# Attention values with the value heads stationary, two heads in the two column halves, and the attention output kept by dimension

**Trace summary.** One profiled execution on the slowest core, in us unless ns is written; L12 is line 12 of the kernel. 1 busy time (PEld: TensorE's weight loads), 2 busy tenths in 40 slices (PEclk: granted clock), 3 DMA queues, 4 the chain that ended last, 5 costly groups with the idle time before them and its releaser, 6 DMA issues. The chain is left out here.

```text
span 1465.2 us, 20845 instructions
## 1 busy us (share of the span) xinstructions
PE 1433.7 (98%) x7108; PEld 1157.5 (79%) x7108; DVE 1237.3 (84%) x1244; ACT 1000.1 (68%) x851; POOL 319.9 (22%) x153
## 2 busy tenths in 40 slices
PE   8999999799999999999999999999999999999997
PEld 7887778676888888888888888888888888888885
DVE  6666654588999999999999999999999999999994
ACT  6435662345777777777777777777777777777773
POOL 2455261110211111111111122221111111111111
PEclk9999999889999999999999999999999999999999
DMA  7102005196999999999999999999999999999991
GB/s 277 59 0 116 1 1 201 55 360 262 397 383 379 373 376 381 378 378 381 379 373 377 372 374 383 379 377 378 371 375 375 375 376 377 377 379 379 378 350 34
DMA packets 89042, 450.34 MB, mean 307 GB/s; under 512 B 9025, under 2 KB 10065, under 8 KB 56241
## 3 DMA queue, kind: packets, MB, share of 16 engines
q1 hardware_dynamic: 81008, 421.84, 74.1%
q0 software_dynamic: 7392, 25.96, 7.7%
q10 hardware_dynamic: 608, 2.11, 0.4%
HBM read 433.09 MB, written 16.78 MB: 307 GB/s over the span
## 5 line engine op out<-in xcount | busy, mean ns | idle before, releaser
L1258 DVE TENSOR_TENSOR w_lo<-w,w_hi 128x2048 fp32r<-128x2048 f32 x384 | 858.1, 2279 | 0.1
L734 ACT ACTIVATE w_hi<-w 128x2048 fp32r<-128x2048 f32 x384 | 713.9, 1908 | 86.0 <-PE ps L1620 85.4
L1620 PE MATMUL ps<-w_hi,x_hi 128*128 128x512 f32 x1040 | 296.4, 407 | 3.1 <-DVE x_lo L1268 2.3
L1620 PE MATMUL ps<-w_lo,x_hi 128*128 128x512 f32 x1040 | 282.0, 393 | 0.0
L1620 PE MATMUL ps<-w_hi,x_lo 128*128 128x512 f32 x1040 | 280.6, 391 | 0.0
L538 POOL DMA_INDIRECT out<-y_tok,s_idx x32 | 176.0, 5501 | 452.3 <-POOLq L537 452.3
L1620 PEld LDWEIGHTS ps<-w_lo,x_hi 128*128 128x128 f32 x1040 | 197.1, 189 | 42.8
L1620 PEld LDWEIGHTS ps<-w_hi,x_lo 128*128 128x128 f32 x1040 | 196.1, 189 | 42.2
L1620 PEld LDWEIGHTS ps<-w_hi,x_hi 128*128 128x128 f32 x1040 | 186.8, 190 | 49.0 <-issue 13.1
L1620 PE MATMUL ps<-w_hi,act_hi 128*128 128x512 f32 x496 | 154.9, 393 | 1.5 <-issue 1.5
L1620 PE MATMUL ps<-w_hi,act_lo 128*128 128x512 f32 x496 | 154.5, 393 | 0.0
(11 more groups left out here) (258 smaller groups left out, 1416.0 us busy)
## 6 DMA issues: line engine op xcount, KB each, us to landing
w<-in_w SPq DMA_DIRECT2D x384, 1024.0 KB, 7.9
raw<-in_w_in SPq DMA_DIRECT2D x8, 1024.0 KB, 8.8
raw<-in_w_out SPq DMA_DIRECT2D x1, 4096.0 KB, 13.8
acc<-in_x SPq DMA_DIRECT2D x4, 512.0 KB, 4.9
hf_rows<-hf ACTq DMA_DIRECT2D x4, 512.0 KB, 2.8
out<-acc SPq DMA_DIRECT2D x4, 512.0 KB, 3.0
raw<-in_w_in SPq DMA_DIRECT2D x2, 512.0 KB, 7.9
x_tok<-hf_rows,g_idx POOLq DMA_INDIRECT x34, 8.5
```

The costliest lines, as they stand in the source:

```text
L734: act.activation(w_hi[slot(i, c) % HR][:, :], ring[slot(i, c)][:, :], ACT.Copy).then_inc(hi_done, 1)
L1258: dve.tensor_tensor(w_lo_at[slot(i, c)][:, :], at_c[:, :], w_hi[slot(i, c) % HR][:, :].bitcast(F32), ALU.subtract).then_inc(lo_done, 1)
L1620: last = pe.matmul(bank(b), lhs[:, k, :], rhs[:, cols], start=(begin and j == 0 and m == 0), stop=(end and j == len(pieces) - 1 and m == 2))
```

**Starting point.**

| what | value |
|---|---|
| median of 3 runs | 1467.65 us (1466.63 to 1469.74) |
| the profiled execution, its own time | 1467.08 us |
| its span in the trace | 1465.2 us |
| PE busy in the span | 1433.7 us (98%) |
| 124.50 to 161.00 us (mostly group A): PE, DVE, ACT busy | 36.50, 27.17, 23.00 us |
| 161.00 to 222.80 us (mostly group B): PE, DVE, ACT busy | 61.78, 34.24, 38.95 us |
| 222.80 to 227.20 us (turning the result): PE, DVE, ACT busy | 3.50, 2.07, 2.37 us |

**Task.**

```python
def windowed_sink_gqa(q, k, v, q_gain, k_gain, sinks, slopes):
    ...
    o, _ = banded_attention(qh, kh, vh, A_HALF_WINDOW, 1,
                            slopes.reshape(hkv, r), sinks.reshape(hkv, r))
    return o.transpose(0, 3, 1, 2, 4).reshape(b, s, hq * hd)

# banded_attention, the part that matters here
    p = jnp.exp(s - m[..., None])
    denom = jnp.sum(p, axis=-1)
    if sink is not None:
        denom = denom + jnp.exp(sink_f - m)
    o = jnp.einsum('nhrbqk,nhbkd->nhrbqd', p, vb.astype(jnp.float32)) / denom[..., None]

# the layer
        x = x + jnp.concatenate([out_a, out_b], axis=-1) @ w_out[i]
        hf = rms_norm(x, ffn_norm_g[i])
        x = x + moe_ffn(hf, w_router[i], b_router[i], w1[i], b1[i], w2[i], b2[i])
```

**Change tried.** The product with the values swaps its two sides. The 64 columns of a value head become the stationary side, the transposed exponentials (128 tokens) move, and the two heads of a pair go to partitions 0 to 63 and 64 to 127 of the bank, in the two column halves of the array, in alternation. A group's result so lies by dimension and needs no transposes at the end. The reciprocals, which lie by token, are spread over 128x512 by VectorE, turned by four transposes per group into bank 5, and copied to `inverse` by ScalarE; VectorE then multiplies the group's bank with it. ScalarE and VectorE split each group into high and low parts during the next one. The 32 transposes and the four large splits behind attention go. In group A the rows of w_out are loaded in the order of the head pairs (r, r+4). The bias tables of group B and the group results (att) move into parts of qkv that are read out by then; GpSimd begins group B's tables after the thirteenth turned piece rather than after all projections.

```diff
@@ -136,7 +136,8 @@
         low_i = at("low_i", [P, 896], I32, r1 + 74240 + 3584)
         tmp_a = at("tmp_a", [P, 896], F32, r1 + 74240 + 7168)
         tmp_b = at("tmp_b", [P, 896], F32, r1 + 74240 + 10752)
-        table_b = at("table_b", [P, 2, 2, 896], F32, r1 + 90 * KB + 16384)
+        table_b = [at(f"table_b{n}", [P, 896], F32, r1 + (n * PROJ_W + ATT) * 4) for n in range(4)]
+        att = [at(f"att{n}", [P, SEQ], F32, r1 + n * PROJ_W * 4) for n in range(4)]
         sumsq = at("sumsq", [P, 4, NT, 8], F32, r1 + 88576)
         own_sinks = at("own_sinks", [P, AQ], F32, r1 + 89088)
         neg_max = at("neg_max", [P, 16], F32, r1 + 89152)
@@ -387,8 +391,12 @@
                 sp.wait_ge(chunk_used, number(i, c) - CH + 1)
 
             wait_half_used(sp, 9)
-            sp.dma_start(wout_sb, w_out[0].rearrange("(k p) n -> p k n", p=P)).then_inc(wout_in, 16)
-            sp.wait_ge(att_turned, 2 * NT)
+            for hh in range(2):
+                sp.dma_start(wout_sb[hh * HD:(hh + 1) * HD, 0:4, :],
+                             w_out[0, hh * 4 * HD:(hh + 1) * 4 * HD].rearrange("(k d) n -> d k n", d=HD)
+                             ).then_inc(wout_in, 16)
+            sp.dma_start(wout_sb[:, 4:8, :], w_out[0, AQ * HD:].rearrange("(k p) n -> p k n", p=P)).then_inc(wout_in, 16)
+            sp.wait_ge(att_lo_done, ND)
             b1_halves = b1[0].rearrange("e (n h c) -> e h n c", h=2, c=512)
             for q in range(4):
                 sp.dma_start(bias_raw[q * NE:(q + 1) * NE, :, :], b1_halves[:, q // 2]).then_inc(bias_in, 16)
...
@@ -498,7 +506,7 @@
             bias_tables("a", 1, 0)
             bias_tables("a", 1, 1)
             head_factors(3)
-            pool.wait_ge(qkv_done, 20)
+            pool.wait_ge(qkt_turned, 13)
             for it in (2, 3):
                 for s in range(2):
                     bias_tables("b", it, s)
@@ -661,6 +669,15 @@
                 act.activation(sink_e[:, 8 * s:8 * s + 8], sink_d[:, 8 * s:8 * s + 8], ACT.Exp
                                ).then_inc(sink_e_ready, 1)
 
+            def copy_recip(g):
+                act.wait_ge(recip_turned, g + 1)
+                act.activation(inverse[:, :], bank(5), ACT.Copy).then_inc(recip_copied, 1)
+
+            def att_high(g):
+
+                act.wait_ge(o_read, g + 3)
+                act.activation(xt_hi[:, g, :], att[g % 4][:, :], ACT.Copy).then_inc(att_hi_done, 1)
+
             def kind_of(n):
 
                 return "a" if n < 32 else "b", n // 16, n % 16
@@ -675,17 +692,18 @@
                     copy_unit(kind, it, u)
                 if kind == "a" and u % UN == 5:
                     sink_exp(it, u // UN)
+                if n >= UN and u % UN == 3:
+                    copy_recip(n // UN - 1)
+                if n >= UN and u % UN == 6:
+                    att_high(n // UN - 1)
                 if kind == "b" and u % 2 == 1:
                     hi, loaded, _lo = wout_split(it, u // 8)
                     piece = slice((u // 2) % 4 * 512, ((u // 2) % 4 + 1) * 512)
-                    act.wait_ge(wout_in, 16)
+                    act.wait_ge(wout_in, 48)
                     act.activation(hi[:, piece], loaded[:, piece], ACT.Copy).then_inc(wout_hi_done, 1)
 
-            for t in range(NT):
-                act.wait_ge(att_turned, 2 * t + 2)
-                act.activation(xt_hi[:, :, t * P:(t + 1) * P], bank(2 * t, 2).rearrange("p (k n) -> p k n", k=ND),
-                               ACT.Copy).then_inc(att_copied[0], 1)
-
+            copy_recip(NP - 1)
+            att_high(NP - 1)
             act.wait_ge(bias_in, 64)
             act.activation(bias_rows[:, :, :], bias_raw[:, :, :], ACT.Copy).then_inc(bias_split_hi, 1)
 
...
@@ -993,18 +1011,23 @@
                     dve.wait_ge(den_ready, it * 2 + s + 1)
                 dve.reciprocal(recip[:, u8], den[:, u8]).then_inc(recip_ready, 1)
 
-            def normalise(kind, it, s, heads):
-                u8 = slice(8 * s, 8 * s + 8)
-                dve.wait_ge(recip_ready, it * 2 + s + 1)
-                dve.wait_ge(pv_done, it * 2 + s + 1)
-                for hh in heads:
-                    if kind == "a":
-                        col = it * 2 * HD + ((s + 4 * hh) * HD + ATT)
-                    else:
-                        col = (it - 2) * 4 * HD + ((2 * s + hh) * HD + ATT + AQ * HD)
-                    o = bank(6 + s).rearrange("p (i h d) -> p i h d", h=2, d=HD)[:, :, hh, :]
-                    r = recip[:, u8].rearrange("p (i h) -> p i h", h=2)[:, :, hh:hh + 1].to_broadcast([P, NT, HD])
-                    dve.tensor_tensor(qkv[:, :, bass.ds(col, HD)], o, r, ALU.mult).then_inc(o_read, 1)
+            def spread(g):
+
+                dve.wait_ge(recip_ready, g + 1)
+                dve.tensor_copy(att[g % 4][:, :].rearrange("p (u d) -> p u d", d=HD),
+                                recip[:, 8 * (g % 2):8 * (g % 2) + 8].unsqueeze(2).to_broadcast([P, 8, HD])
+                                ).then_inc(recip_spread, 1)
+
+            def normalise(g):
+
+                dve.wait_ge(pv_done, g + 1)
+                dve.wait_ge(recip_copied, g + 1)
+                dve.tensor_tensor(att[g % 4][:, :], bank(6 + g % 2), inverse[:, :], ALU.mult).then_inc(o_read, 1)
+
+            def att_low(g):
+                dve.wait_ge(att_hi_done, g + 1)
+                dve.tensor_tensor(att_lo[g][:, :], att[g % 4][:, :], xt_hi[:, g, :].bitcast(F32), ALU.subtract
+                                  ).then_inc(att_lo_done, 1)
 
             def softmax_part(n):
                 kind, it, u = "a" if n < 32 else "b", n // 16, n % 16
@@ -1024,21 +1047,20 @@
                     copy_unit(kind, it, u)
                 if n + LEAD < 4 * 16:
                     softmax_part(n + LEAD)
-                before_it, before_s = (it, 0) if u >= 8 else (it - 1, 1)
-                if before_it >= 0:
-                    before_kind = "a" if before_it < 2 else "b"
+                g = n // UN - 1
+                if g >= 0:
                     if u % UN == 1:
-                        invert(before_kind, before_it, before_s)
-                    elif u % UN in (2, 4):
-                        normalise(before_kind, before_it, before_s, (u % UN // 2 - 1,))
+                        invert("a" if g < 4 else "b", g // 2, g % 2)
+                    elif u % UN == 2:
+                        spread(g)
+                    elif u % UN == 4:
+                        normalise(g)
+                    elif u % UN == 7:
+                        att_low(g)
             invert("b", 3, 1)
-            normalise("b", 3, 1, (0, 1))
-
-            for t in range(NT):
-                dve.wait_ge(att_copied[0], t + 1)
-                cols = slice(t * P, (t + 1) * P)
-                dve.tensor_tensor(att_lo[:, :, cols], bank(2 * t, 2).rearrange("p (k n) -> p k n", k=ND),
-                                  xt_hi[:, :, cols].bitcast(F32), ALU.subtract).then_inc(att_copied[1], 1)
+            spread(NP - 1)
+            normalise(NP - 1)
+            att_low(NP - 1)
 
             dve.wait_ge(bias_split_hi, 1)
             for q in (1, 3):
@@ -1459,27 +1481,41 @@
                 k0, k1 = keys(kind, i)
                 pe.wait_ge(exp_done, it * 16 + u + 1)
                 pe.wait_ge(pt_copied[u % 2], it * 8 + u // 2 + 1)
+                n = it * 8 + u // 2
+                if u % 2 == 1 and n % 4 == 2 and n >= 6:
+                    pe.wait_ge(recip_copied, (n - 2) // 4)
                 for k in range(k1 - k0):
                     last = pe.transpose(bank(4 + u % 2)[:, k * P:(k + 1) * P], probs[:, u % 4, k * P:(k + 1) * P],
                                         ident[:, :])
                 last.then_inc(turned, 1)
 
-            def values(kind, it, u):
-                s, hh, i = u // UN, u % 2, (u % UN) // 2
+            def values(kind, it, p):
+
+                s, i = p // 4, p % 4
                 k0, k1 = keys(kind, i)
-                pe.wait_ge(pt_copied[u % 2], it * 8 + u // 2 + 2)
-                if u % UN == 0:
-                    pe.wait_ge(o_read, it * 4 + 2 * s + 2)
+                for half_copied in pt_copied:
+                    pe.wait_ge(half_copied, it * 8 + p + 2)
+                if i == 0:
+                    pe.wait_ge(o_read, it * 2 + s + 1)
                 for k in range(k0, k1):
-                    if kind == "a":
-                        v = qkv[:, k, VA + hh * HD:VA + (hh + 1) * HD]
-                    else:
-                        v = qkv[:, k, bass.ds((it - 2) * 4 * HD + ((2 * s + hh) * HD + VB), HD)]
-                    last = pe.matmul(bank(6 + s)[:, (u % UN) * HD:(u % UN + 1) * HD],
-                                     probs_t[:, u % 4, (k - k0) * P:(k - k0 + 1) * P], v,
-                                     start=(k == k0), stop=(k == k1 - 1))
-                if u % UN == UN - 1:
+                    for hh in range(2):
+                        if kind == "a":
```

(62 more changed lines are left out.)

**Estimate beforehand.** TensorE was taken to bound attention. Group B's 8 us, group A's 2.5 and the tail's 2.6, less 3 for array changes and bank waits, made 10 us: 1457.5 us, range 1450 to 1466.

**After the run.** New time over old: 0.9975, so close to no change.

| | before | after |
|---|---|---|
| median | 1468.63 us (1466.17 to 1471.20, 16 runs) | 1465.68 us (1462.04 to 1467.69, 16 runs) |
| ratio to before | | 0.9975, 95% interval 0.9967 to 0.9983 |
| profiled execution, its span | 1467.08, 1465.2 us | 1462.41, 1460.6 us |

What follows compares the result with a forecast made beforehand.

Steps and rivals of the forecast that it cites:

- TensorE bounds attention: Attention, 120 to 222 us: TensorE is busy almost without a gap, so time taken from its steps moves the end.
- A value pass falls from 115 to 75 ns by overlap of the column halves: Group B's value passes: sixteen take 1.2 us instead of 1.84, giving 10 us over sixteen steps before the new transposes.
- strongest rival: Value passes: column halves don't overlap, sixteen take 2.4 us, attention grows about 18 us, kernel 1483 us; slower overall 0.13.
- The new transposes cost 2 us in group B: Group B in attention: its share of the new transposes of the reciprocals takes 2 us off the 10 us gain.
- the 2.5 forecast: Group A in attention: passes would give 6 us less 2, but VectorE is already busy, so 2.5 us counted.
- the 8 forecast: Group B in attention: 10 us from sixteen steps' value passes, less 2 us for new transposes, a gain of 8.
- Changes between full and halved array, and the wait for the shared bank, 3 us together: Array mode changes and waits for the bank the turned reciprocals share: a loss of 3 us together.
- The tail gives 2.6 us: Behind attention: 3.71 us of transposes and waits go; projection begins at GpSimd's last split's end, 224.57 not 227.21, gaining 2.6 us.
- After attention the gain reaches the end: Behind attention the same work follows, so the whole 10 us gain should reach the kernel's end.

**Why the prediction was wrong.**

The forecast was 1457.5 us, 10 us faster, with a range of 1450 to 1466. The median was 1465.68, at the edge of the range, and the gain 3 us, under a third of the forecast.

**The main cause.** GpSimd's differences of w_out, instructions of 4.5 us each, stood in TensorE's way twice. The prediction put the first at nothing, and had the second move forward by all that attention gained.

First, VectorE's new spread of the reciprocals, a copy from SBUF to SBUF, does not run beside them. Alone it takes 0.42 us; the three that met a difference took 4.16, 2.58 and 4.50 us and ended 0.3 us after it, and TensorE waited behind them for 3.13, 1.54 and 4.18 us. Second, the projection cannot begin before the last difference has ended, at 219.47; it began at 220.29. With the four differences cut into pieces of 512 columns, each begun as soon as ScalarE had rounded that piece, and nothing else changed, the kernel took 1459.79 us against 1468.06 before, ratio 0.9937 (0.9924 to 0.9951) in place of 0.9975: about 5.6 us more (0.0038 of 1468), most of what was missing. With the spread on ScalarE and the differences whole, the four steps of attention beside a difference took 13.84 us, no longer than the four ahead of them (13.83), where they had taken 16.18 against 13.21 with the spread on VectorE. So the long wait in attention comes from VectorE's held copy, and not from the bank of the turned reciprocals or ScalarE's copy of them.

The prediction counted VectorE's added work but not what it would run beside. The Trainium skill, "SBUF — State Buffer", section "Who interferes with whom", says that VectorE and GpSimd share a pair of ports that an instruction holds to its end, and that VectorE needs it in copies in a mode with two ports and, against a GpSimd instruction that reads SBUF, with two inputs in SBUF. The trace agrees for these forms: the copy waited, and a product of two SBUF tiles in its place took 4.44, 2.85 and 4.77 us. The page has a copy in that mode contend with GpSimd whatever GpSimd does; zeros written in place of the differences held one for 3.17 us, but beside a GpSimd TENSOR_SCALAR a copy took only 0.54 us, so the measurement narrows the rule there.

**TensorE bounds attention: right before, not after.** TensorE was busy all of 98.3 us from 124.5 to 222.8. Afterwards it was idle 3.13 of the ten us from 190 and 4.18 in the ten from 210, and in group A 1.10 of the ten from 130, for a copy of VectorE's.

**A value pass falls from 115 to 75 ns by overlap of the column halves: right in kind, the gain too small in size.** It measured 64 ns, and sixteen passes 1.03 us instead of 1.2. With the passes of each head in a row they took 1.51 us, against 1.84 with the old sides. So the alternation of the halves gives 0.48 us of the 0.81, and the swap of sides alone the other 0.33, which the prediction had as a loss: it put a pass without overlap at 150 ns, for which it gave no row, and the pass measured 94. Hence its strongest rival, 1483 us without overlap, was also wrong: with the passes of each head in a row the kernel took 1468.96 us (one execution), about the time of the kernel before. The Trainium skill, "TensorEngine Tiling (Array Packing)", section "When to Use Tiling", recommends this swap with two column halves where 64 or fewer columns move, and the trace agrees: 1.03 us in place of 1.84.

**The new transposes cost 2 us in group B: too low.** A step that turns the reciprocals took 3.89 us where ordinary steps took 3.11, so 0.78 us a group where I had 0.5, before any meeting with GpSimd: 0.58 for the four transposes and 0.20 for a wait for their bank, which the exponentials' transposes use too. Group A gave 2.15 us over four groups (42.31 to 40.16), close to the 2.5 forecast. Group B gave 2.26 us in each of two groups (15.47 to 13.21), and lost 0.7 in the third (16.18). Four groups at 2.26 would be 9 us, more than the 8 forecast, so it is not the passes or the transposes that the result lacks.

**Changes between full and halved array, and the wait for the shared bank, 3 us together: about right, as an estimate.** An ordinary step of B became 0.76 us shorter where its value passes became 0.81 shorter, which leaves 0.05 a step. Over 32 steps, with 0.20 us of wait in each of seven groups, that is an estimate of 3 us, if group A pays the same.

**The tail gives 2.6 us: wrong.** From the last score product to the projection it gave 0.5 (14.50 to 14.03). I had the projection begin when GpSimd's last difference ends, which it nearly does (219.47 and 220.29), but had that end move forward by as much as attention. It moved by 5.1 us (224.57 to 219.47), and the last score product by 6.45 (212.71 to 206.26): the difference begins when ScalarE has rounded the last piece and takes 4.5 us, while TensorE's last steps got shorter. Behind its end stood 0.8 us more, of the held spread and its transposes. With the spread on ScalarE the projection waited 3.04 us for nothing but this difference.

**After attention the gain reaches the end: not whole.** The projection up to the first gather took 2.3 us longer, 63.56 against 61.29. TensorE had been idle for 4.18 us ahead of it, and the granted clock was 0.66 of full speed on average from 220 to 225 us, partly at its lower level of 1.2 GHz; the first eight passes took 3.44 us (220.29 to 223.73), where they had taken 1.93 before (227.21 to 229.14). Another 0.53 us went in a wait for VectorE, which had the bias rows to do first. Starting the projection still earlier made that wait 2.14 to 2.76 us. The expert layer itself took the same 1176.7 us in both traces.

**What stays open.** The profiled runs differ by 4.6 us and the medians by 3. The profiled execution of the changed kernel is one of seven, of sixteen, whose mean granted clock was 0.986 to 0.989; their median is 1463.2 us. In the other nine the clock was 0.982 to 0.984, and their median is 1466.3. No trace shows one of those nine. The clock can fall behind the wait in attention: with zeros in place of the differences it was 0.50 of full speed from 194 to 196 us, behind a wait of 2.12 us, and the value passes there took 1.91 us instead of 1.03. Whether this is what the nine lost is not shown. The 5.6 us that the pieces gave by the medians are not in the traces either: these differ by only 2.6 us at their ends (1460.6 and 1458.0). The one with pieces began attention 1.6 us later, then had attention 2.5 us shorter and the stretch from the last score product to the projection 4.4, and gave 1.6 back in the projection and 1.1 after the first gather. How much of the gain in the medians comes from the spreads and how much from the earlier last difference was not separated by times.

**What to carry to other kernels.**

When a change adds a copy or a two-input operation between SBUF tiles to VectorE, look in the trace for long GpSimd instructions beside it, and cut those into pieces: one that must wait then waited for a piece here. When the bounding engine gets faster, side chains that start late in the stage (here a rounding and a 4.5 us difference) become its end, and the next wait stands behind that; the product with 64 columns moving was worth the swap of its sides here, and alternating its halves gave more than the swap alone.

**What the runs showed of the hardware that was not expected.**

- A VectorE copy of 128x512 in SBUF takes 0.42 us alone and up to 4.50 us beside a GpSimd subtraction; a product of two SBUF tiles, 0.69 us alone, took up to 4.77. Zeros on GpSimd hold the copy as well: it was held over two writes of zeros that followed each other at once (3.55 us together), while between two pieces of subtraction that did the same it got in after the first (0.92 us). Beside a GpSimd TENSOR_SCALAR from 132.16 to 134.68 us, the copy at 132.90 took only 0.54 us.
- VectorE's copies from PSUM to SBUF kept their 0.69 us beside the same subtractions.
- Behind waits of TensorE of 2.12 and 4.18 us its granted clock fell to the level of 1.2 GHz (0.50 of full speed from 194 to 196 us in one trace, from 221 to 223 in another); behind one of 3.13 us in the trace of the changed kernel it stayed at 1.00.
- The cost of value passes falls in two steps, 115, 94 and 64 ns: old sides, swapped sides in a row, swapped sides in alternation.
- A GpSimd subtraction of 512 columns took 1.27 us; four take 5.1 us where one of 2048 columns took 4.5.
